# Convolution taps as 64x64 quarters on TensorE: 16 taps there instead of 12, their diagonals formed by GpSimd

### What does this kernel compute?

```python
def conformer_conv(x, w_pw1, b_pw1, w_dw, b_dw, g, b, w_pw2, b_pw2):
    h = x @ w_pw1 + b_pw1                     # 1024 -> 2048, "pw1"
    a, gate = jnp.split(h, 2, axis=-1)
    h = a * jax.nn.sigmoid(gate)              # "glu"
    h = lax.conv_general_dilated(             # 31 taps, each feature by itself
        h, w_dw[:, None, :].astype(h.dtype), window_strides=(1,),
        padding=[(CONV_WIDTH_2 - 1, 0)],
        dimension_numbers=("NWC", "WIO", "NWC"),
        feature_group_count=D_MODEL) + b_dw
    h = jax.nn.silu(layer_norm(h, g, b))
    return h @ w_pw2 + b_pw2
```

### Which lines change?

TensorE takes 16 taps and VectorE 15. A 128x128 diagonal has only two quarters that aren't zero, so a tap becomes two products of 64x64 with 256 columns. Odd taps write each half of the features to the other half of the partitions of a second PSUM bank; ScalarE copies that bank with its halves exchanged into `turned`, and VectorE adds `turned` and then the first bank. The compact diagonals (64 wide, for all 16 taps and 8 tiles) are formed by GpSimd with 16 instructions late in the stage "up", which comes before; ScalarE forms none.

```diff
-PE_TAPS = 12
+PE_TAPS = 16
...
+    pack[:, K0["half"]:K0["half"] + HD] = np.tile(np.eye(HD), (2, 1))
...
-        diag = k2.rearrange("p a (b c) -> p (a b) c", c=P)
-        DIAGS = DT * T // P
+        diag = att_t[:, ATT - PE_TAPS * DT * HD:ATT]\
+            .rearrange("p (i k c) -> p i k c", k=DT, c=HD)
...
+        TAP_BANKS = [[bank[4], bank[7]], [bank[5], bank[6]]]
...
+            pool.wait_ge(half_done, 2 * C0["up"] + 92)
+            for i in range(PE_TAPS):
+                nc.gpsimd.tensor_tensor(diag[:, i, :, :], C("half").unsqueeze(1).broadcast_to([P, DT, HD]),
+                                        vec[:, V0["w_dw"] + i * 8:V0["w_dw"] + i * 8 + 8].unsqueeze(2)
+                                        .broadcast_to([P, DT, HD]), ALU.mult).then_inc(diag_made, 1)
...
                         for i in range(PE_TAPS):
                             n = k * PE_TAPS + i
-                            pe.wait_ge(diag_made, n + 1)
-                            nc.tensor.matmul(bank[4 + pair_][:, k % 2 * T:k % 2 * T + T],
-                                             diag[:, n % DIAGS, :], glu[:, k, i:i + T],
-                                             start=(i == 0), stop=(i == PE_TAPS - 1))\
-                                .then_inc(diag_used, 1)
+                            pe.wait_ge(diag_made, i + 1)
+                            out = TAP_BANKS[pair_ % 2][i % 2]
+                            if i < 2 and k % 2 == 0 and pair_ >= 2:
+                                pe.wait_ge(pre_ready, 4 + pair_ - 1)
+                            for s in range(2):
+                                rows_ = slice(s * HD, (s + 1) * HD)
+                                home = slice((s ^ i % 2) * HD, ((s ^ i % 2) + 1) * HD)
+                                last = nc.tensor.matmul(out[home, k % 2 * T:k % 2 * T + T],
+                                                        diag[rows_, i, k, :], glu[rows_, k, i:i + T],
+                                                        start=(i < 2), stop=(i >= PE_TAPS - 2))
+                            last.then_inc(diag_used, 1)
...
-            def diagonals(n0, n1):
-                for n in range(n0, min(n1, DT * PE_TAPS)):
-                    if n >= DIAGS:
-                        sc.wait_ge(diag_used, n - DIAGS + 1)
-                    act_(diag[:, n % DIAGS, :], ident, ACT.Copy,
-                         scale=V("w_dw", n % PE_TAPS * 8 + n // PE_TAPS)).then_inc(diag_made, 1)
-
-            diagonals(0, DIAGS)
             for j in range(8):
...
-                if j >= 2:
-                    diagonals(DIAGS + (j - 2) * PE_TAPS,
-                              DIAGS + (j - 1) * PE_TAPS if j < 7 else DT * PE_TAPS)
+                for p in ([j // 2 - 1] if j in (2, 4, 6) else [3] if j == 7 else []):
+                    sc.wait_ge(diag_used, (2 * p + 2) * PE_TAPS)
+                    if p:
+                        sc.wait_ge(pre_ready, 4 + p)
+                    for s in range(2):
+                        ins = act_(turned[s * HD:(s + 1) * HD, :, :],
+                                   TAP_BANKS[p % 2][1][(1 - s) * HD:(2 - s) * HD, :]
+                                   .rearrange("p (a b) -> p a b", a=2), ACT.Copy)
+                    ins.then_inc(turned_taps, 1)
...
                 ve.wait_ge(dve_step, step[0])
-                ve.wait_ge(diag_used, (j + 1) * PE_TAPS)
+                ve.wait_ge(turned_taps, j // 2 + 1)
+                own(vx.tensor_tensor(pre[:, j - 1:j + 1, :], pre[:, j - 1:j + 1, :], turned[:, :, :], ALU.add))
                 vx.tensor_tensor(pre[:, j - 1:j + 1, :], pre[:, j - 1:j + 1, :],
-                                 pair(bank[4 + j // 2][:, :]), ALU.add).then_inc(pre_ready, 1)
+                                 pair(TAP_BANKS[j // 2 % 2][0][:, :]), ALU.add).then_inc(pre_ready, 1)
```

More of the change, by code:

```diff
@@ L119 @@
 _consts = [("ident", P), ("rot", P), ("iota", P), ("freq", 1), ("lower", EPG * EPG),
-           ("before", P), ("ones", P), ("row", 1), ("base", 2 * NG), ("index", NG)]
+           ("before", P), ("ones", P), ("row", 1), ("base", 2 * NG), ("index", NG), ("half", HD)]
 K0, _n = {}, 0
@@ L321, in build @@
         sg2 = rn.take(2, T)
+        turned = rn.take(2, T)
         mtmp = cgate
@@ L446, in build @@
         glu_sig = sem("glu_sig")
-        mix_b = sem("mix_b")
+        turned_taps = sem("turned_taps")
         logits = sem("logits")
@@ L624, in build @@
         token_root = small[:, 344:346]
-        h_biased = q2
+        h_biased = k2
         row_stats = small[:, 346:370].rearrange("p (t c s) -> p t c s", t=TT, c=2)
@@ L876, in moments @@
                     pe.wait_ge(squared, norm_pair(name, q))
+                    if q == 0:
+                        pe.wait_ge(pre_ready, 4 + 3)
                     last = averaged(bank[4], squares(name), q)
```

### What did one profiled run look like?

The page is one execution under the profiler, slowest core; times in us unless marked ns, Lnnn a source line. Parts: engine busy times, 40 slices in busy tenths (PEclk is TensorE's granted clock), DMA queues, the critical chain, the costliest instruction groups (busy, mean ns, idle before and its releaser), DMA issues. The chain is left out here.

```text
span 2178.0 us, 36687 instructions
## 1 busy us (share of the span) xinstructions
PE 2092.8 (96%) x12886; PEld 1861.6 (85%) x12886; DVE 1587.5 (73%) x2332; ACT 1295.0 (59%) x1976; POOL 30.2 (1%) x45
## 2 busy tenths in 40 slices
PE   7999998999999999999999999999999899999998
PEld 6999987899999999888888788788888797788886
DVE  4665466589987888655555579689999476799996
ACT  4334545454457777544444465578888464788884
POOL 1000000000000000000000000010000000100000
PEclk9999999999999999999999999999999999999999
DMA  5454522455554444555555522289999442499994
GB/s 196 165 165 166 173 78 98 154 185 183 183 176 144 137 139 142 184 193 193 193 193 193 193 86 78 78 305 367 367 373 361 159 137 93 154 369 372 374 366 179
DMA packets 119650, 437.91 MB, mean 201 GB/s; under 512 B 13482, under 2 KB 13525, under 8 KB 118896
## 3 DMA queue, kind: packets, MB, share of 16 engines
q1 hardware_dynamic: 117504, 426.82, 55.8%
q0 software_dynamic: 2032, 9.54, 1.3%
HBM read 432.63 MB, written 3.67 MB: 200 GB/s over the span
## 5 line engine op out<-in xcount | busy, mean ns | idle before, releaser
L545 ACT ACTIVATE wh<-ring 128x1024 fp32r<-128x1024 f32 x812 | 856.2, 1059 | 543.2 <-PE bank L818 519.2
L551 DVE TENSOR_TENSOR lows<-ring,wh 128x1024 fp32r<-128x1024 f32 x372 | 454.1, 1224 | 317.6 <-ACT wh L545 316.4
L816 PE MATMUL bank<-xh,wh 128*128 128x256 f32 x2080 | 602.5, 290 | 24.0 <-DVE xl L609 13.0
L817 PE MATMUL bank<-xl,wh 128*128 128x256 f32 x2080 | 591.7, 284 | 0.0
L551 DVE TENSOR_TENSOR wl<-ring,wh 128x1024 fp32r<-128x1024 f32 x440 | 529.5, 1223 | 81.0 <-ACT wh L545 64.9
L818 PE MATMUL bank<-xh,lows 128*128 128x256 f32 x1824 | 519.7, 285 | 0.0
L816 PEld LDWEIGHTS bank<-xh,wh 128*128 128x128 f32 x2080 | 402.3, 193 | 29.5 <-issue 23.2
L817 PEld LDWEIGHTS bank<-xl,wh 128*128 128x128 f32 x2080 | 402.6, 194 | 2.5 <-issue 2.4
L818 PEld LDWEIGHTS bank<-xh,lows 128*128 128x128 f32 x1824 | 353.6, 194 | 0.0
L816 PE MATMUL bank<-wh,xh 128*128 128x512 f32 (+1 forms) x704 | 258.4, 367 | 3.9 <-DVE xl L2360 1.2
L818 PE MATMUL bank<-wh,xl 128*128 128x512 f32 (+1 forms) x704 | 256.8, 365 | 0.0
(11 more groups left out here) (346 smaller groups left out, 2499.4 us busy)
## 6 DMA issues: line engine op xcount, KB each, us to landing
ring<-in_weights SPq DMA_DIRECT2D x812, 512.0 KB, 4.2
bias_rows<-big POOLq DMA_DIRECT2D x1, 1536.0 KB, 6.3
h<-in_x POOLq DMA_DIRECT2D x1, 1024.0 KB, 9.0
big<-in_keys POOLq DMA_DIRECT2D x1, 1024.0 KB, 5.0
kept_h<-big POOLq DMA_DIRECT2D x1, 1024.0 KB, 5.7
h<-kept_h POOLq DMA_DIRECT2D x1, 1024.0 KB, 5.0
pre_t<-in_last POOLq DMA_DIRECT2D x1, 1024.0 KB, 5.0
att_t<-bias_rows POOLq DMA_DIRECT2D x8, 128.0 KB, 2.5
```

Of the source, the lines that this page charges most:

```text
L545: nc.scalar.activation(hi, ring[:, x % RING, :], ACT.Copy).then_inc(hi_ready, 1)
L551: nc.vector.tensor_tensor(lo, ring[:, x % RING, :], hi.bitcast(F32), ALU.subtract)\
L816: nc.tensor.matmul(out, w[0], x[0], start=start, stop=False, **kw)
L817: nc.tensor.matmul(out, w[0], x[1], start=False, stop=False, **kw)
```

### How long did it take before?

| what | before |
|---|---|
| time, median of 3 runs | 2174.26 us (2171.8 to 2178.63) |
| profiled execution | 2179.98 us, span 2178.0 us |
| PE busy | 2092.8 us, 96% |
| DVE busy | 1587.5 us, 73% |
| ACT busy | 1295.0 us, 59% |
| POOL busy | 30.2 us, 1% |

### Faster or slower?

Faster: a run takes 0.74% less time than it did.

| | before | after |
|---|---|---|
| time, median of 5 runs | 2174.26 us (2171.48 to 2178.63) | 2158.38 us (2152.94 to 2164.57) |
| ratio | | 0.9926, 95% interval 0.9902 to 0.9951 |
| profiled execution | 2179.98 us, span 2178.0 us | 2152.94 us, span 2151.1 us |

What follows compares the result with a forecast made beforehand. PE and DVE were taken to limit the convolution together. Early start -4.7 and DVE's four pairs -10 gave -15 us, less a few for the hand-over: 2161 us, 8 in 10 between 2155 and 2181; faster by over 0.3% 0.62.

Steps and rivals of the forecast that it cites:

- VectorE's share sets the period: Convolution: DVE loses 3.2 us of multiply-adds and gains a 0.69 us add, 2.5 us less per pair, 10 us in all.
- Four quarters at once: TensorE's taps in the convolution: 128 records a pair overlap four at a time, 7.1 us, 18 us with projections, below DVE's 19.
- the way to the other side: Convolution: only two quarters overlap, PE takes 25.0 us a pair, 3.5 more, about 2185 us; slower given 0.19.
- The early start: Ahead of pw1: ACT no longer forms 16 diagonals, 4.8 us before the weight split; whole stage begins about 4.7 us earlier.
- The hand-over: Convolution: passing the taps' second bank over ACT costs a few us, taken off the gain.

### Why was the prediction right, and where its terms were off?

The forecast was 2161 us, 13 us off, and 2158.38 was measured. The main cause of the gain is that VectorE does four taps fewer in each pair of feature tiles while TensorE can take them over in less time than it had for twelve. The convolution's stage, taken from ScalarE's small exponential directly ahead of pw1 to the transfer that GpSimd issues behind the norm of the convolution's output product, is 14.15 us shorter in the trace. With the four taps given back to VectorE and everything else left as changed, 10.3 us of these were gone, and the median went from 2158.38 to 2167.70 us. The second cause is ScalarE's preparation that no longer stands ahead of pw1: that step alone, in the kernel before, gave 6.0 us.

- **VectorE's share sets the period: right.** It was predicted to lose 3.2 us of multiply-adds a pair and to gain one add, 2.5 us net. Its chain went from 14.33 to 11.18 us and the add took 0.69 us, with no wait ahead of it in any pair; the period went from 21.5 to 18.7 us, 2.8 less. The four pairs brought 10.7 us where 10 were forecast.
- **Four quarters at once: right, and it was the open step.** No row of before showed that products on different columns of the array overlap; 7.1 us of taps a pair was taken as likelier, 14.1 us as the way to the other side. The changed kernel shows 28.7 / 4 = 7.2 us. With each tap kept on the same two quarters, everything else the same, the taps took 56.2 / 4 = 14.05 us a pair and the kernel 2183.01 us, slower than before by 0.36%. The time of 2185 us given for that way was near as well. The reason given for four at once, that the weight loads are half as wide, doesn't carry the step: the kernel with two quarters has the same narrow loads, and a record costs 0.110 us there instead of 0.056. The Trainium skill, page TensorEngine Tiling (Array Packing), section Tiling Modes, lists four independent tiles of 64x64 and says that different tiles can load weights and multiply in parallel; by this case's traces that holds for fp32, 28.7 us against 56.2.
- **The early start: right in mechanism and size at the place where it acts.** It was put at 4.7 us, the length of the 16 diagonals that ScalarE formed directly before the weight split that pw1 waits for, and the first gated tile did come 4.68 us sooner. To the end of the stage the same step is worth more: 6.0 us with it alone in the kernel before, and 6.25 us lost with 16 copies put back into the changed kernel. What the prediction left out is TensorE's clock: its pause ahead of pw1 was 5.25 us with the diagonals there and under 1 us without, and the granted clock behind it was 0.72 and 1.00. That this makes the difference fits the traces (TensorE falls behind, and VectorE waits 0.36 and 0.43 us in later pairs of the kernel before), but no run shows it by itself.
- **The hand-over: right in sum, named for the wrong place.** A few us were set aside for the copies of the second bank by ScalarE. They cost VectorE no wait in any pair. Behind the last pair's taps a new wait did appear on TensorE: ScalarE waits for TensorE's taps before it copies, and only then makes 3.3 us of biased copies and the squares for the layer norm, so TensorE stood still for 4.07 us and went on at a granted clock of 0.61 and 0.55, near the lower of its two levels. The centring that opens the norm came 4.66 us behind the start of the last add instead of 3.27, 1.4 us lost. Moving the biased copies ahead of the wait brought 1.8 us by the end of the stage, in one trace.

So no term was far off. The forecast of 13 us was 4.7 and 10 less about 2; up to the centring the traces show 4.7 at the first gated tile, 10.7 over the four pairs and 1.4 lost behind them, 14.0 us.

The same stage can be split by experiments instead, each part a difference of two traces: early start alone 6.0 us gained; then all taps as quarters and the second add, still at twelve taps, 2.2 us lost (126.03 to 128.21); then four taps more 10.3 us gained (128.21 to 117.88). That is 14.15 us of the 15.9 us in the medians. The last 1.7 us weren't traced; other kernels of this study show gaps of up to 3.6 us between the two measures.

### What carries over to other kernels?

When two engines are both full in a stage, moving work between them pays only if the receiver gets a cheaper form of it: here zero blocks were cut out of the product, and then the order of the outputs was turned so that all four quarters of the array are in use; two were not enough. Look also at what stands on another engine directly ahead of the first instruction that a stage waits for; 4.8 us of preparation there were worth about 6 us. And when a stage gets shorter, read what follows its last instruction again, as an engine's old order of work can become the next wait.

### What did the runs show of the hardware?

The records of small fp32 products don't get shorter, 376 ns in both placements; what changes is how many overlap: 0.056 us a record with four quarters in turn and 0.110 us with two.

GpSimd's 16 products slowed VectorE down. They ran from 1138.27 us for 27.78 us, under up. VectorE in the window from 1139 to 1165 us, groups of before and then of after:

```profile
L551 DVE TENSOR_TENSOR lows<-ring,wh 128x1024 fp32r<-128x1024 f32 x10 | 12.3, 1226 | 11.9 <-ACT wh L545 11.9
L2360 DVE TENSOR_TENSOR xl<-big,xh 128x512 fp32r<-128x512 f32 x5 | 3.4, 683 | 0.0
```

```profile
L554 DVE TENSOR_TENSOR lows<-ring,wh 128x1024 fp32r<-128x1024 f32 x10 | 17.2, 1720 | 4.0 <-ACT wh L548 4.0
L2374 DVE TENSOR_TENSOR xl<-big,xh 128x512 fp32r<-128x512 f32 x4 | 6.1, 1532 | 0.0
```

The same two kinds of subtraction took 1720 instead of 1226 ns and 1532 instead of 683 ns, some 0.5 to 0.85 us more each, while ScalarE's split in that window kept its length (1061 and 1063 ns). VectorE was busy for 22.57 us of this window instead of 14.51, its idle time ahead of the longer subtractions fell from 11.9 to 4.0 us, and TensorE stayed busy for 26.00 of 26 us, so no cost shows here; in the convolution, where VectorE has no slack, the same 27.8 us would hardly be free; that wasn't tried. This is also why DVE's busy total hardly fell. The Trainium skill, page SBUF — State Buffer, section SBUF: two separate sides, says that VectorE with two inputs in SBUF and GpSimd share a pair of ports that one of them holds for a whole instruction; the lengthened subtractions agree with it, and ScalarE, which isn't on that pair, kept its 1.06 us.

After TensorE's pause of 4.07 us the granted clock was 0.61 and then 0.55 for about 4 us, and it was 1.00 from 1331 to 1336 us where the pause was 0.88 us. In the kernel before, the start of pw1 shows the like: a pause of 5.25 us, then a mean granted clock of 0.72 from 1268 to 1274 us; in the changed kernel, with a pause of 0.73 us there, it was 1.00 from 1262 to 1267 us; with 16 copies put back ahead of pw1 in that kernel, the pause was 5.26 us and the clock 0.55 from 1266 to 1272 us.
